# First weight panel loaded whole, third panel's low part on VectorE, and four groups of out1's last panel ahead of the last chunk

**Trace summary.** How to read it: one execution, slowest core, us unless ns; L and a number is a source line. 1 busy time by engine, 2 the same in 40 slices (tenths; PEclk the granted TensorE clock), 3 DMA queues, 4 the chain that set the end, 5 groups by cost and what they waited for, 6 DMA issues and landing times. The chain is left out here.

```text
span 1319.9 us, 16064 instructions
## 1 busy us (share of the span) xinstructions
PE 1294.5 (98%) x5964; PEld 1018.0 (77%) x5964; DVE 850.3 (64%) x1477; ACT 579.3 (44%) x892; POOL 218.5 (17%) x173
## 2 busy tenths in 40 slices
PE   7999999999999999999999999999999999999997
PEld 5777667888888888888888877787778866667886
DVE  6555764898888378837873375788886355552243
ACT  5344766544443134313432355324573246663332
POOL 2333121000000000000000013440005411124551
PEclk9999999999999999999999999999999999999999
DMA  6211111122222322232222231322122210002421
GB/s 206 92 65 53 44 64 64 65 96 95 96 95 96 101 95 98 97 111 95 100 97 100 96 129 64 128 96 96 65 99 92 96 64 33 33 33 89 163 83 64
DMA packets 18139, 117.01 MB, mean 89 GB/s; under 512 B 1952, under 2 KB 2208, under 8 KB 5024
## 3 DMA queue, kind: packets, MB, share of 16 engines
q1 hardware_dynamic: 16256, 107.62, 23.2%
q10 hardware_dynamic: 1824, 8.59, 1.8%
HBM read 112.01 MB, written 4.19 MB: 88 GB/s over the span
## 5 line engine op out<-in xcount | busy, mean ns | idle before, releaser
L334 POOL TENSOR_TENSOR WL<-RAW,WH 128x512 fp32r<-128x512 f32 x160 | 215.3, 1377 | 1077.2 <-ACT WH L923 1077.2
L360 PE MATMUL PG<-XH,WH 128*128 128x512 f32 x928 | 368.7, 397 | 6.2 <-DVE XL L1653 2.7
L361 PE MATMUL PG<-XL,WH 128*128 128x512 f32 x928 | 362.3, 390 | 0.0
L362 PE MATMUL PG<-XH,WL 128*128 128x512 f32 x928 | 362.2, 390 | 0.0
L923 ACT ACTIVATE WH<-RAW 128x2048 fp32r<-128x2048 f32 x99 | 189.5, 1914 | 335.9 <-PE PG L362 214.5
L360 PEld LDWEIGHTS PG<-XH,WH 128*128 128x128 f32 x928 | 174.6, 188 | 48.3 <-issue 10.5
L361 PEld LDWEIGHTS PG<-XL,WH 128*128 128x128 f32 x928 | 174.8, 188 | 37.3 <-issue 2.3
L362 PEld LDWEIGHTS PG<-XH,WL 128*128 128x128 f32 x928 | 174.6, 188 | 36.6
L1381 DVE TENSOR_TENSOR WL<-RAW,WH 128x2048 fp32r<-128x2048 f32 x59 | 135.0, 2288 | 56.7 <-ACT WH L923 56.5
L1125 ACT ACTIVATE Z<-Z 128x512 f32<-128x512 f32 x32 | 20.3, 633 | 164.7 <-DVE Z L1704 164.7
L1688 DVE TENSOR_TENSOR U<-PG,R 128x1024 f32<-128x1024 f32 x32 | 39.1, 1223 | 49.9 <-PE PG L362 46.0
(11 more groups left out here) (325 smaller groups left out, 2112.7 us busy)
## 6 DMA issues: line engine op xcount, KB each, us to landing
RAW<-panels SPq DMA_DIRECT2D x99, 1024.0 KB, 4.7
x_spill<-XT ACTq DMA_DIRECT2D x1, 2048.0 KB, 6.6
XT<-x_spill ACTq DMA_DIRECT2D x1, 2048.0 KB, 8.1
out<-OT SPq DMA_DIRECT2D x8, 256.0 KB, 2.0
XT<-xT ACTq DMA_DIRECT2D x3, 512.0 KB, 9.5
RGW<-rgw ACTq DMA_DIRECT2D x1, 1024.0 KB, 4.8
RAW<-panels SPq DMA_DIRECT2D x2, 256.0 KB, 4.8
RAW<-panels SPq DMA_DIRECT2D x1, 512.0 KB, 7.9
```

The lines of the kernel that those rows point to most:

```text
L334: ins = pool.tensor_tensor(WL[:, s].rearrange("p a b -> p (a b)")[:, piece], RAW[:, s, piece], WH[:, s].rearrange("p a b -> p (a b)")[:, p ...
L360: pe.matmul(o, WH[:, s, c, ms], xh[:, c, :], start=(c == 0), stop=False)
L361: pe.matmul(o, WH[:, s, c, ms], xl[:, c, :], start=False, stop=False)
L362: mm = pe.matmul(o, WL[:, s, c, ms], xh[:, c, :], start=False, stop=(c == DC - 1))
```

**Old kernel.**

| what | value |
|---|---|
| time, median of 3 runs | 1321.17 us (1320.16 to 1321.57) |
| profiled execution, span | 1319.9 us |
| TensorE (PE) busy | 1294.5 us, 98% |
| VectorE (DVE) busy | 850.3 us, 64% |
| ScalarE (ACT) busy | 579.3 us, 44% |
| GpSimd (POOL) busy | 218.5 us, 17% |
| first matmul of panel 0 starts | 9.88 us |
| first matmul of panel 1 starts | 22.18 us |
| 12 matmuls of 128x512, full clock (starts at 33.23 and 35.95 us) | 2.72 us, 0.227 each |
| VectorE, 128x1024 subtraction at 13.56 us | 1.23 us |
| VectorE, 128x512 subtraction at 10.31 us | 0.68 us |

**Reference program.**

```python
def first_block(x, ...):
    h = rms_norm(x, attn_pre_g)
    proj = jnp.einsum("bsd,de->bse", h, w_in)          # stages in1, fill1
    ...                                                # two kinds of attention
    mix = jnp.concatenate([y_a, y_b], axis=-1)
    x = x + rms_norm(jnp.einsum("bse,ed->bsd", mix, w_out), attn_post_g)   # stage out1
    h2 = rms_norm(x, ffn_pre_g)
    f = conv_ffn(h2, w_up, conv_w, conv_b, w_down)
    return x + rms_norm(f, ffn_post_g)

def reference(x, ...):
    return second_block(first_block(x, ...), ...)
```

**Change tried.** Panel 0 is loaded by one transfer instead of three, and the fourth part of x moves from ScalarE's queue to the SyncE queue, ahead of panel 1. ScalarE splits the first two chunks of x before the first quarters of panel 0, and VectorE likewise. Panel 2's low part is written by VectorE (`lo(0, 3)`, behind the sums of squares) and no longer by GpSimd. Two more dummy matmuls run ahead of the first panel. In `out1`, four chunk groups of panel 3 (twelve matmuls) stand ahead of `high_chunk(7, ...)`, and are left out of the loop behind it.

```diff
--- before.py
+++ after.py
@@ -51,7 +51,7 @@
     NPANELS += _n
 
 LO_STAGES = ("up0", "up1", "dn0", "up2", "dn1", "up3", "dn2", "dn3", "rg")
-LO_ON_DVE = [True] * 2 + [False] * (NPANELS - 2)
+LO_ON_DVE = [True] * 3 + [False] * (NPANELS - 3)
 LO_ON_DVE[FIRST["in2a"][0]] = LO_ON_DVE[FIRST["in2a"][0] + 1] = True
 for _name in LO_STAGES:
     for _p in range(FIRST[_name][0], FIRST[_name][0] + FIRST[_name][1]):
@@ -233,7 +233,6 @@
 
         loaded_x = [sem(f"loaded_x{k}") for k in range(4)]
         loaded_lam = sem("loaded_lam")
-        first_in = [sem("first_in0"), sem("first_in1")]
         loaded_c = sem("loaded_c")
         loaded_b2 = sem("loaded_b2")
         loaded_f = sem("loaded_f")
@@ -257,6 +256,7 @@
             return named[name]
 
 
+        FIRST_TILES = [(0, 4), (0, 5), (0, 6), (1, 4)]
         IDX_PLACES = {3: {4 + 2 * n: n for n in range(6)}, 4: {2 + 2 * n: 6 + n for n in range(6)}}
 
         block = ctx.enter_context(nc.Block())
@@ -281,10 +281,9 @@
 
         @block.sync
         def _(sp):
-            for q in range(3):
-                piece = slice(512 * q, 512 * q + 512 if q < 2 else 2048)
-                sp.dma_start(RAW[:, 0, piece], panels[0][:, piece]).then_inc(raw_in[0] if q == 2 else first_in[q], 16)
-            sp.dma_start(XT[:, 4:6, :], xT_chunks(2)).then_inc(loaded_x[2], 16)
+            sp.dma_start(RAW[:, 0, :], panels[0]).then_inc(raw_in[0], 16)
+            for k in (2, 3):
+                sp.dma_start(XT[:, 2 * k:2 * k + 2, :], xT_chunks(k)).then_inc(loaded_x[k], 16)
             sp.dma_start(RAW[:, 1, :], panels[1]).then_inc(raw_in[1], 16)
             sp.dma_start(LV[:], lamv_in).then_inc(loaded_lam, 16)
             with sp.Fori(1, NPANELS // 2) as i:
@@ -474,7 +473,7 @@
                 return chunk_done
 
             pe.wait_ge(consts, 3)
-            keep_warm(16)
+            keep_warm(18)
             acc1 = once("n1_acc")
             pe.wait_ge(once("first_lo"), 1)
             one_panel(0, 0, ready=(once("x1_split"), 0), first=True)
@@ -665,17 +664,19 @@
             mix_sums(4)
             high_chunk(5, (3,))
             high_chunk(6, range(4))
-            high_chunk(7, range(4)).then_inc(panel_done, 1)
             p = FIRST["out1"][0] + 3
             pe.wait_ge(w_lo, p + 1)
+            pe.wait_ge(evac, p - 1)
+            for t, c in FIRST_TILES:
+                out_pass(PX[:, (0, 2)[t], :], p, t, c, 4)
+            high_chunk(7, range(4)).then_inc(panel_done, 1)
             for t in range(NB):
-                if t == 1:
-                    pe.wait_ge(evac, p - 1)
                 if t == 3:
                     pe.wait_ge(evac, p)
                 o = PX[:, (0, 2, 3)[t], :] if t < 3 else PG[:, 0, :]
                 for c in range(4, DC):
-                    mm = out_pass(o, p, t, c, 4)
+                    if (t, c) not in FIRST_TILES:
+                        mm = out_pass(o, p, t, c, 4)
                 mm.then_inc(once("y1_tile") if t < 3 else panel_done, 1)
             turn_all("n2", Y4, lambda: pe.wait_ge(evac, FIRST["out1"][0] + 4))
 
@@ -983,21 +984,20 @@
                         act.activation(dst[:, c, :], src[:, c, :], ACT.Copy, scale=col(cname, c)).then_inc(once(name), 1)
 
             act.dma_start(COL[:], cols_in).then_inc(loaded_c, 16)
-            for k in (0, 1, 3):
+            for k in (0, 1):
                 act.dma_start(XT[:, 2 * k:2 * k + 2, :], xT_chunks(k)).then_inc(loaded_x[k], 16)
+            act.wait_ge(loaded_c, 16)
             for k in range(4):
-                if k < 2:
-                    act.wait_ge(first_in[k], 16)
-                    act.activation(WH[:, 0, 2 * k:2 * k + 2, :].rearrange("p a b -> p (a b)"),
-                                   RAW[:, 0, 512 * k:512 * k + 512], ACT.Copy).then_inc(once("first_hi"), 1)
-                if k == 2:
-                    act.wait_ge(raw_in[0], 16)
-                    act.activation(WH[:, 0, 4:8, :].rearrange("p a b -> p (a b)"), RAW[:, 0, 1024:2048], ACT.Copy).then_inc(w_hi, 1)
-                if k == 0:
-                    act.wait_ge(loaded_c, 16)
                 act.wait_ge(loaded_x[k], 16)
                 for c in (2 * k, 2 * k + 1):
                     act.activation(XH[:, c, :], XT[:, c, :], ACT.Copy, scale=col("attn_pre", c)).then_inc(once("x1_hi"), 1)
+                if k == 0:
+                    act.wait_ge(raw_in[0], 16)
+                    for q in range(2):
+                        act.activation(WH[:, 0, 2 * q:2 * q + 2, :].rearrange("p a b -> p (a b)"),
+                                       RAW[:, 0, 512 * q:512 * q + 512], ACT.Copy).then_inc(once("first_hi"), 1)
+                if k == 1:
+                    act.activation(WH[:, 0, 4:8, :].rearrange("p a b -> p (a b)"), RAW[:, 0, 1024:2048], ACT.Copy).then_inc(w_hi, 1)
             squares("n1", SQ1, XT, (0,))
             hi(1, 1, 0)
             squares("n1", SQ1, XT, (1, 2, 3))
@@ -1417,20 +1417,21 @@
             for j, heads in enumerate(PAIR_HEADS):
                 for m, h in enumerate(heads):
                     dve.memset(QSC[m * HD:(m + 1) * HD, j:j + 1], SCALE / SLOPES_1[h]).then_inc(once("q_scales"), 1)
+            dve.wait_ge(loaded_c, 16)
+            split("x1_split", "x1_hi", XT, "attn_pre", tiles=(0, 1))
             for k in range(2):
                 dve.wait_ge(once("first_hi"), k + 1)
                 dve.tensor_tensor(WL[:, 0, 2 * k:2 * k + 2, :].rearrange("p a b -> p (a b)"), RAW[:, 0, 512 * k:512 * k + 512],
                                   WH[:, 0, 2 * k:2 * k + 2, :].rearrange("p a b -> p (a b)").bitcast(F32), ALU.subtract)\
                     .then_inc(once("first_lo"), 1)
-                if k == 0:
-                    dve.wait_ge(loaded_c, 16)
-                split("x1_split", "x1_hi", XT, "attn_pre", tiles=(2 * k, 2 * k + 1))
+            split("x1_split", "x1_hi", XT, "attn_pre", tiles=(2, 3))
             dve.wait_ge(w_hi, 1)
             dve.tensor_tensor(WL[:, 0, 4:8, :].rearrange("p a b -> p (a b)"), RAW[:, 0, 1024:2048],
                               WH[:, 0, 4:8, :].rearrange("p a b -> p (a b)").bitcast(F32), ALU.subtract).then_inc(w_lo, 1)
             split("x1_split", "x1_hi", XT, "attn_pre", tiles=range(4, DC))
             lo(1, 2)
             add_pairs("n1", SQ1, 3)
+            lo(0, 3)
 
             step_(dve.tensor_scalar(SUBLN, col("subln", 0), 1.0 - LAMBDA_INIT, None, ALU.mult))
             dve.wait_ge(loaded_lam, 16)
```

**Outcome.** Run time stayed within half a per cent, down by 0.25%.

The kernel after took 1317.78 us (1317.39 to 1318.78, 10 runs) against 1320.74 us (1320.01 to 1322.19, 10 runs) of the kernel before: a ratio of 0.9975 with a 95% interval of 0.9966 to 0.9984. The kernel became faster by 3.0 us, not by the 7.8 us forecast. The profiled execution spans 1315.6 us against 1319.9 us, 4.3 us less. Each is a single execution: that of the kernel before took 1322.0 us, 1.3 us over its median, that of the kernel after 1317.39 us, its fastest, so the traces show where time was gained and the medians how much.

The account below looks back on a forecast made before the run. The prediction took TensorE, 98% busy, to bound the kernel. The start's 3.4 + 1.8 + about 1, less 0.8 and 0.7, made 4.7 us; with 3.1 us from out1, 7.8 us: 1313.4 us, range 1309.5 to 1318.0.

Parts of the forecast that it names:

- 4.7 us at the start: Start: 3.4 us idle, 1.8 of clock and about 1 for the split, less 0.8 idle left and 0.7 for the norm factor.
- 3.1 us in out1: out1: twelve matmuls fill the wait, saving 2.3 us idle and 1.6 slow clock; 3.1 taken, as VectorE's chain ends last.
- the first matmul comes 0 to 1 us later: Panel 0: first matmul 0 to 1 us later, since high parts of x now stand ahead of the panel's.
- a late first x chunk: Start: the first chunk of x could land late behind whole 8 KB panel rows.
- likelier misses: A late first x chunk behind whole 8 KB panel rows, and a new clock fall at the later start.
- its way to a slower kernel: First x chunk 2 to 3 us later, half clock in panel 0 for some 5 us, out1's gain lost: 1324 us, chance 0.03.
- The clock fall that was to go: Panel 1, after the wait for the squares: clock of 0.57 for 4 us should go, gaining about 1.8 us.
- "about 1 us" for splitting panel 1: Start: the new order of loads lets ScalarE split panel 1 without waiting for the last x chunk, about 1 us.
- The overlap of VectorE's adds with GpSimd: Start: GpSimd's low part of panel 2 slows the third and last adds; on VectorE they end about 2.1 us sooner.
- hole of 3.4 us: Panel 1: TensorE stops 3.4 us until VectorE has added the squares of x; all but 0.8 us counted as won.
- The limit by the norm factor: Panel 2 awaits the norm factor's evacuation, behind VectorE's extra 2.3 us of work: 0.7 us lost.

**Why the size of the gain was missed, and what of the prediction held.**

The prediction was faster by 7.8 us, to 1313.4 us: 4.7 us at the start and 3.1 us in out1. Measured were 3.0 us, to 1317.78 us (ratio 0.9975, 0.9966 to 0.9984). The time lies inside the given range of 1309.5 to 1318.0 us, near its upper end; the direction was right and the size was not, because the start brought a third of its share or less.

**Main cause.** Most of the measured gain comes from out1, the product with `w_out`: 2.9 of 4.3 us in one trace and of 3.4 us in another. The four groups of its last panel put alone into the kernel before gave 0.9979 (0.9970 to 0.9988), and the whole change gave 0.9975 and, run again, 0.9972, which these intervals do not tell apart. The start, which was to bring 4.7 us, brought 1.4 us in the one trace and 0.6 us in the other, because the new loads and the new order of splits moved the first matmul of panel 0 from 9.88 to 13.58 us, behind which TensorE ran at half clock. With the loads and the order of before put back, and the rest of the change kept, the kernel took 1315.39 us, 0.9957 of before (0.9944 to 0.9971), the fastest of all.

**The step that failed: "the first matmul comes 0 to 1 us later".** It had no term in the sum that gave 4.7 us for the start. The first matmul came 3.7 us later. From it to the end of panel 1 TensorE took 24.58 us instead of 29.67, 5.1 us less; the delay left 1.4 us of that. It has three parts:

- The first two chunks of x landed at 9.38 us instead of 8.15, 1.23 us later. In the first 8.1 us SyncE's queue moved 1.53 MB in 381 packets and ScalarE's, with x in it, 0.68 MB in 377. With panel 0 loaded in its old pieces it was 0.95 and 0.88 MB, x landed at 8.19 us, and the kernel took 1316.84 us. The Trainium skill, "DMA: Bandwidth & Descriptors", section "Queues, rings and completion order", says that a DMA engine goes round the queues packet by packet; the equal counts with unequal bytes agree with that, but with the pieces the counts were 391 and 488, and no run shows whether the profile's packets are those that the page means. That the pieces decide the landing does not rest on it. The prediction named a late first x chunk as one of its likelier misses, and 2 to 3 us of it in its way to a slower kernel, but its sum had nothing for it.
- A table load of ScalarE, 1.28 us, ran at 2.92 us before, while ScalarE had nothing to do. In the change the first activation stands behind the waits for the column constants and for x, and the load started only when x had landed, at 9.38 us. It was overlooked: it has no line in the diff. One small activation ahead of the waits put it back under them, and the kernel took 1316.27 us.
- High parts of both chunks of x now precede those of the panel, and VectorE's low parts of x precede the panel's: 1.19 us. This was the part for which the prediction gave its 0 to 1 us.

**The clock fall that was to go came back elsewhere.** Forecast was 1.8 us gained by the granted clock behind the mean square; that stretch did rise from 0.57 to 1.00. From the mean square to the end of panel 1 TensorE took 9.27 us instead of 10.94, 1.7 us gained. But after 5.1 us without a matmul the first panel ran at the lower of the two levels (granted 0.50) up to about 17 us, and 9 matmul starts took 3.75 us where 2.04 us is the full pace: 1.7 us lost again. The prediction named this too as one of its likelier misses and had nothing for it in the sum.

**The "about 1 us" for splitting panel 1 without waiting for the last x chunk did not come.** ScalarE's wait of 0.95 us for that chunk is gone, but it began panel 1's high part at 18.52 instead of 17.90 us, as its work had started later. TensorE's wait ahead of panel 1 is gone too, because panel 0 itself ended that late: panel 1 started at 26.17 instead of 22.18 us, 3.4 us after VectorE had finished its low part. First the kernel before, then the kernel after:

```profile
22.18 0.50 PE L360 MATMUL PG<-XH,WH 128*128 128x512 f32 x1 [0.92 <-DVE WL L1381]
```

```profile
18.52 1.90 ACT L924 ACTIVATE WH<-RAW 128x2048 fp32r<-128x2048 f32 x1
20.46 2.29 DVE L1381 TENSOR_TENSOR WL<-RAW,WH 128x2048 fp32r<-128x2048 f32 x1 [1.22 <-ACT WH L924]
...
26.17 0.39 PE L359 MATMUL PG<-XH,WH 128*128 128x512 f32 x1
```

TensorE runs without a break from 13.58 us to 57.6 us, ahead of an idle of 1.0 us that the kernel before has too, so a later first matmul reaches the end: brought forward by 1.40 us, it brought panel 1's end forward by 1.35 us.

**The overlap of VectorE's adds with GpSimd was read rightly, but two parts of the change act on the same hole.** Beside GpSimd's low part the last add took 1.64 us, without it 0.69 us, and the three pair adds 4.84 against 3.74 us. The Trainium skill, "SBUF — State Buffer", section "SBUF: two separate sides", says that a VectorE instruction with two SBUF inputs contends with a GpSimd instruction that reads SBUF; the trace agrees. With the old start VectorE's low part was worth 2.8 us (1318.16 to 1315.39), less than forecast even there: 1.36 us of idle was left, not 0.8, and the clock brought 1.6 us. With the new start the traces show nothing gained by it: put back on GpSimd, the kernel took 1318.54 us (0.9979 of before) against 1318.07 (0.9972), and from the mean square to the end of panel 1 it took 9.26 us against 9.27, because ScalarE could hand over that panel only after the late panel 0, when the adds had ended. The late first matmul closes the hole of 3.4 us by pushing idle time to the front. The sum counted the hole as time won and the delay as nothing.

**The limit by the norm factor did not bind.** Forecast was 0.7 us lost in panel 2's wait for the evacuation of panel 0. It was done at 36.93 us, and TensorE ended panel 1 at about 38.1 us; with the old start at 35.13 against 36.03 us. In the kernel after:

```profile
35.52 1.41 DVE L1484 SCALAR_TENSOR_TENSOR PROJ<-PG,SM,R 128x512 f32<-128x512 f32 x2 [3.41 <-ACT R L948]
```

**out1 held: 3.1 us forecast, 2.88 us measured.** The 2.29 us of idle and the 0.63 us matmuls are gone, worth 4.2 us on TensorE (3.9 forecast): 2.88 gained and 1.31 given back. Then, as forecast, the chain of VectorE's copies and token factors ends last, and TensorE idles 1.31 us ahead of the turn back. The four groups alone shortened this stage by 2.86 us.

**What stays open.** In two profiles of the same kernel, with first matmuls at 13.58 and 13.66 us, the half clock lasted to about 17.0 and 18.5 us, and the end of panel 1 differed by 0.8 us. In the first the dummy matmuls had ended 5.11 us before the first matmul, in the second 6.15 us, and there the clock was at 0.50 before it started (from 12 to 13 us). What decides that was not tried. Nor was the kernel after tried with the pieces and the early table load together.

**What to carry to other kernels.**

Before moving what stands first on an engine, list what rides on it unseen: here a table load of 1.28 us moved with the first activation's waits, and longer rows in one queue left the other 0.68 MB instead of 0.88 in the same 8.1 us. Where one chain feeds all later work without a break, price the moment of its first matmul first; a hole that closes further on is no gain if the start has moved by as much. Work that needs nothing of the last step can go into the wait for it, and its gain is read where the next chain ends: here TensorE won 4.2 us and VectorE's chain left 2.9.

**What was not expected of the hardware.**

- The granted clock behind a pause of 2.3 to 3 us was not the same from one execution to the next, with the same commands ahead of the first matmul. After 2.53 us without a matmul in the kernel before, and 2.95 us in the one with out1's four groups alone, the stretch from 8 to 12 us was granted 1.00; after 2.32 us in the kernel with the old start, 0.70.
- GpSimd's four subtractions took 1.60 us each on average beside VectorE's work (6.39 us for four) and 1.26 us without the adds (5.02 us); both engines pay for the overlap, VectorE more (the last add 1.64 us instead of 0.69).
- VectorE's loss was about 1 us for one instruction at each of three sizes. Beside GpSimd the last pair add of 128x1024 took 2.33 us (at 24.55 us) instead of about 1.25 (a third of 3.74), the 128x512 add 1.64 us instead of 0.69, and a reduction of 128x64 took 1.22 us instead of 0.21 (at 28.54 us in the kernel before, at 30.59 us in the kernel after).
